# Moving weight loads between stages of a transformer block, and a split from GpSimd to VectorE

**Profiler page.** How to read it: one execution, slowest core, us unless ns; L and a number is a source line. 1 busy time by engine, 2 the same in 40 slices (tenths; PEclk the granted TensorE clock), 3 DMA queues, 4 the chain that set the end, 5 groups by cost and what they waited for, 6 DMA issues and landing times.

```text
span 1338.4 us, 14416 instructions; the slowest of 8 cores (1326.5 to 1338.4 us)
## 1 busy us (share of the span) xinstructions
PE 1125.3 (84%) x5438; PEld 822.2 (61%) x5438; DVE 1030.7 (77%) x1233; ACT 668.6 (50%) x855; POOL 45.5 (3%) x56
## 2 busy tenths in 40 slices
PE   0476669799989997899999886998999998898987
PEld 0355557687767776788877675756555654544443
DVE  0678869867886876678777677588899998889797
ACT  3622236646445363422323123376777866667666
POOL 2011110000000000000001000000000000000000
PEclk9687779999999998899999788998999999999999
DMA  9798952747666554456748997699999999999995
GB/s 269 223 283 267 290 166 86 192 121 215 166 161 192 190 170 129 155 178 206 233 136 243 281 284 250 213 313 319 327 331 328 335 328 337 329 327 335 326 340 193
DMA packets 149254, 326.82 MB, mean 244 GB/s; under 512 B 6098, under 2 KB 61570, under 8 KB 142974
## 3 DMA queue, kind: packets, MB, share of 16 engines
q1 hardware_dynamic: 146560, 316.06, 74.2%
q0 software_dynamic: 2016, 5.60, 2.6%
q10 hardware_dynamic: 608, 4.23, 1.0%
HBM read 325.31 MB, written 0.56 MB: 243 GB/s over the span
## 4 chain that ended last, share of the span: by engine, by line
PE 34%; DMA 30%; DVE 24%; ACT 5%; issue 4%; SPq 3%; POOL 0%; DVEq 0%; ACTq 0%
DVE w_lo L1520 9%; DMA raw<-w_ada 7%; DMA raw<-w_up 6%; DVE ada_one L1560 4%; DMA raw_ffn<-w_up 4%; PE acc L588 4%; PE acc L590 4%; PE acc L592 4%; DMA raw<-w_in 4%; SPq L517 3%; PE G L618 3%; DMA raw_ffn<-w_down 2%; DVE gate L1560 2%; PE nbG L826 2%; ACT w_hi L1073 2%
## 5 line engine op out<-in xcount | busy, mean ns | idle before, releaser
L1073 ACT ACTIVATE w_hi<-raw 128x1024 fp32r<-128x1024 f32 x164 | 167.9, 1052 | 165.0 <-DMA raw<-w_in 136.5
L1520 DVE TENSOR_TENSOR w_lo<-raw,w_hi 128x1024 fp32r<-128x1024 f32 x164 | 197.9, 1222 | 42.9 <-ACT w_hi L1073 42.3
L1520 DVE TENSOR_TENSOR w_lo<-raw_ffn,w_hi 128x1024 fp32r<-128x1024 f32 x176 | 209.7, 1219 | 26.6 <-ACT w_hi L1073 26.1
L1073 ACT ACTIVATE w_hi<-raw_ffn 128x1024 fp32r<-128x1024 f32 x176 | 180.2, 1054 | 70.6 <-DMA raw_ffn<-w_up 27.6
L588 PE MATMUL acc<-x_hi,w_hi 128*128 128x512 f32 x416 | 174.8, 420 | 9.3 <-DVE w_lo L1520 8.9
L590 PE MATMUL acc<-x_lo,w_hi 128*128 128x512 f32 x416 | 173.9, 418 | 0.0
L592 PE MATMUL acc<-x_hi,w_lo 128*128 128x512 f32 x416 | 172.1, 414 | 0.0
L1560 DVE SCALAR_TENSOR_TENSOR ada_one<-raw,cond,ada_one 128x1024 f32<-128x1024 f32 x97 | 124.4, 1282 | 22.8 <-DMA raw<-w_ada 20.1
L588 PEld LDWEIGHTS acc<-x_hi,w_hi 128*128 128x128 f32 x416 | 82.6, 199 | 27.7 <-issue 12.0
L1047 PE MATMUL G<-w_hi,hid 128*128 128x512 f32 x176 | 79.0, 449 | 18.7 <-DVE w_lo L1520 18.4
L592 PEld LDWEIGHTS acc<-x_hi,w_lo 128*128 128x128 f32 x416 | 82.5, 198 | 15.4
(11 more groups left out here) (384 smaller groups left out, 2062.4 us busy)
## 6 DMA issues: line engine op xcount, KB each, us to landing
raw<-w_ada SPq DMA_DIRECT2D x62, 1024.0 KB, 6.9
raw_ffn<-w_up SPq DMA_DIRECT2D x52, 1024.0 KB, 23.3
raw<-w_in SPq DMA_DIRECT2D x49, 1024.0 KB, 7.7
raw_ffn<-w_down SPq DMA_DIRECT2D x26, 1024.0 KB, 28.6
raw<-w_up SPq DMA_DIRECT2D x20, 1024.0 KB, 23.1
kv<-w_ada SPq DMA_DIRECT2D x32, 512.0 KB, 10.9
raw<-w_ada SPq DMA_DIRECT2D x24, 512.0 KB, 11.3
raw_ffn<-w_out SPq DMA_DIRECT2D x10, 1024.0 KB, 16.9
```

The lines of the kernel that those rows point to most:

```text
L1073: A(part_at(w_hi, part), src_of(part), ACT.Copy).then_inc(S["hi_ready"], 1)
L1520: TT(part_at(w_lo, part), src_of(part), part_at(w_hi, part).bitcast(F32), ALU.subtract)\
```

**Timings so far.**

- median of 3 runs: 1333.31 us
- the profiled execution itself: 1340.17 us
- its span, slowest core: 1338.4 us
- TensorE, VectorE, ScalarE busy: 84%, 77%, 50% of the span
- HBM read: 325.31 MB, 243 GB/s over the span
- DMA share, steps five to eight (571 to 690 us): 0.44 to 0.76
- DMA share, attention's first group (737 to 791 us): 0.89 to 0.96
- DMA share, channel mixer (from 1000 us): 0.95
- the chain's wait for a `w_in` load in phase two, at 249.78 us: 7.76 us

**Reference program.**

```python
def reference(x, c, w_ada, b_ada, ..., w_in, ..., w_out, ..., w_up, ..., w_down):
    cond = jax.nn.silu(c)
    mod = jnp.einsum("bd,de->be", cond, w_ada[l]) + b_ada[l]     # 2048 x 12288
    sh_m, sc_m, ga_m, sh_f, sc_f, ga_f = jnp.split(mod, 6, axis=-1)
    h = modulate(rms_norm(x, norm_mix_pre[l]), sh_m, sc_m)        # 512 x 2048
    proj = h @ w_in            # heads of attention: fq, fk, fv; of the delta rule: q, k, v; gates
    o_a = rms_norm(forgetting_attention(...))                     # 8 heads x 128
    o_b = rms_norm(gated_delta_rule(...)) * silu(gate)            # 8 heads x 128, chunks
    y = concat([o_a, o_b]) @ w_out
    x = x + ga_m * rms_norm(y)
    h = modulate(rms_norm(x), sh_f, sc_f)
    x = x + ga_f * rms_norm(conv_ffn(h, w_up, ..., w_down))       # 2048 -> 2 x 5632 -> 2048
```

**Change tried.** Four edits. Eight `w_ada` loads move from attention's units to steps five to eight (each step takes 8 instead of 6). `x_lo` is computed by VectorE inside its order of phase one instead of by GpSimd. The first ten loads of phase two have five places instead of four. The eleventh `w_ada` group adds up in another buffer than the tenth and twelfth.

```diff
-ADA_BEHIND = [0] * 9 + [2, 2] * 4 + [3, 3] * 4 + [4, 4, 4, 4, 3, 3, 2]
+ADA_BEHIND = [0] * 9 + [2, 2] * 4 + [4, 4] * 4 + [3, 3] + [2] * 5
...
-    A_ORDER += [("mods", _q), ("shift", 4 * _q), ("lo", 3 * _q), ("shift", 4 * _q + 1)]
     _next = [("ada", n) for n in range(8 * _q + 8, 8 * _q + 16)] if _q < 3 else []
-    A_ORDER += _next[:1] + [("shift", 4 * _q + 2), ("lo", 3 * _q + 1), ("shift", 4 * _q + 3)]
-    A_ORDER += _next[1:2] + [("lo", 3 * _q + 2)] + _next[2:]
+    A_ORDER += [("mods", _q), ("shift", 4 * _q), ("shift", 4 * _q + 1), ("x_lo", 4 * _q), ("lo", 3 * _q)]
+    A_ORDER += [("shift", 4 * _q + 2), ("x_lo", 4 * _q + 1), ("shift", 4 * _q + 3), ("x_lo", 4 * _q + 2)]
+    A_ORDER += _next[:1] + [("x_lo", 4 * _q + 3), ("lo", 3 * _q + 1)] + _next[1:2] + [("lo", 3 * _q + 2)] + _next[2:]
...
-    _free = (0, 1, 2, 7, 8, 9, 10) if _at < N_PHASE_A else (0, 1, 2, 10) if _at < N_KV_SLOT_END else (0, 1, 2)
+    _free = (0, 1, 2, 7, 8, 9, 10) if _at < N_PHASE_A else (0, 1, 2, 9, 10) if _at < N_PHASE_A + 10 else (0, 1, 2, 10) if _at < N_KV_SLOT_END else (0, 1, 2)
...
-    elif _at < N_PHASE_A + 4:
+    elif _at < N_PHASE_A + 5:
...
-        ada_acc = [one_, gate_, one_, gate_, one_, one_, two_, one_, two_, one_, one_, one_]
+        ada_acc = [one_, gate_, one_, gate_, one_, one_, two_, one_, two_, one_, two_, one_]
...
-            for k in range(KB):
-                pool.wait_ge(S["h_hi_done"], k + 1)
-                TT(xs(x_lo, k), xs(xnT, k), xs(x_hi, k).bitcast(F32), ALU.subtract).then_inc(S["h_ready"], 1)
-
...
+                elif kind == "x_lo":
+                    v.wait_ge(S["h_hi_done"], n + 1)
+                    TT(xs(x_lo, n), xs(xnT, n), xs(x_hi, n).bitcast(F32), ALU.subtract).then_inc(S["h_ready"], 1)
```

**Effect.** New time over old: 1.0337, so slower.

The changed kernel takes 1377.84 us (median of 5 runs, 1375.01 to 1379.15), the kernel before 1333.31 us beside it: a ratio of 1.0337, 95% interval 1.0319 to 1.0355. It is 44.5 us slower. Lines behind `x_lo` stand four lower in the new file (`ada` is L1556 instead of L1560, `lo` L1516 instead of L1520), those of VectorE's later stages one lower.

A forecast was written before the change was run, and what follows sets the result against it. The prediction took loads to set attention's pace before, TensorE and chains between engines after, and late w_in loads to hold steps five to eight. Sum: 1333 + 38 lost - 25 gained = 1346 us, range 1318 to 1368 us.

The forecast's parts named there:

- The main cause: Steps five to eight: places come round in VectorE's order, so w_in loads are released later; about 44 us with attention's start.
- the first load: Steps five to eight: a step's next first w_in load lands near 628, not 618.85; 6 to 8 us in three steps.
- attention's start: Start of attention: the same later release of the first w_in load costs some 7 us.
- the second load: Steps five to eight: second w_in load released later holds ScalarE's copy for level five, some 4 us in each of four steps.
- the waits partly overlap: Late w_in loads in the steps and at attention's start: of about 44 us only 38 counted.
- The leftovers: Background items a step leaves over: the first is the sixth w_ada load, releasing the next first w_in load; no cost given.
- Attention's gain: Attention: heads with three loads instead of five take 14.5 us, not 18; four heads and lighter units give back about 17 us.
- the accumulator: Attention: the separate accumulator gives back some 2 us.
- x's low halves on VectorE: Phase one: sixteen more subtractions on VectorE, but the shift takes 0.74 us alone, not 1.77 beside GpSimd; 2 us gained.
- the fifth place: Phase two: a fifth place for loads takes perhaps 4 of the 7.76 us of its wait.
- The other side: Steps five to eight: TensorE's queued products hide most late loads, ending near 1316 us; faster by over 0.5% had 0.23.

**Why the prediction was right in direction and wrong in size.**

The prediction was 1346 us, slower, with 1318 to 1368 as its range. The time was 1377.84 us: 44.5 us lost, where 13 were forecast.

**The main cause** was named in the prediction, and the runs show it: steps five to eight of the delta rule took 264.8 us instead of 201.3 on the slowest cores, most of it because their `w_in` loads came late. In these steps the two `w_in` loads share three places with the `w_ada` loads and start only when VectorE has consumed the load three before them. With eight instead of six `w_ada` loads in a step, both start later against the triangular solve, and ScalarE, which takes its instructions in order, waits for them ahead of instructions that the triangular solve needs. With the same loads taken earlier in each step, the kernel took 0.9929 of the time before instead of 1.0337. With only ScalarE's two roundings moved, each behind an instruction that the solve needs, it took 0.9996, and of the 66.4 us that these steps had lost as a mean of the eight cores, 44.9 came back. The rival cause, that a step has no room for two more loads in any order, falls with the kernel that takes them earlier: the same 39.5 us of VectorE's work in a step fitted into 50.1 us instead of 63.9.

**The step that failed is the size of the steps' loss.** The prediction had 21 us for the first load in three steps, 7 us at attention's start and 16 us for the second load in four, and then took 38 of these 44 us, "as the waits partly overlap". The trace has 63.5 us in the steps and 11.5 us ahead of attention's logits, 75 us in all. Where the 37 us between them lie:

- The second load: 4 us a step in the prediction. With it rounded one level later, alone, the kernel gained 2.3%, some 31 us, nearly 8 us a step. The hold itself was sized well in step seven, where the copy for level five came 4.2 us late. What was left out is what follows: around and behind the wait TensorE's granted clock was 0.69 for 11 us. And the steps were not alike: TensorE's own wait for this copy was 7.80 us in step five, 3.58 and 3.44 in six and seven, 5.36 in eight (1.71 in step five and none in the others before).
- The first load: 6 to 8 us a step. From the end of VectorE's work of the old step to the new step's first product with TensorE's transpose it went from 6.0 to 15.5 us in step seven, so 9.5 us, and TensorE's clock was 0.50 for 6 us behind it. The load took 7.90 us to land instead of 6.3, with a DMA share of 1.02 meanwhile.
- The leftovers, VectorE's background instructions that a step leaves to the next: six of 8.0 us instead of two of 2.6 us stand ahead of the solve. The prediction used them only as the place where the load is released and gave them no price. With ScalarE's rounding of the first load moved behind the solve's exponential, 16 us came back of an expected 32, as these instructions still stood ahead of the solve. With both roundings moved, TensorE still waited 4.33, 4.33 and 3.85 us for them in steps six to eight.
- The low halves of the second load: two more `ada` instructions stand ahead of them in VectorE's order, and TensorE waited 2.50 us for one of them in each of steps five to seven. The prediction has no term for this. The wait stayed with both roundings moved and went when VectorE took the same work earlier in the step.
- The overlap: there was none to speak of. Moving the two roundings singly took 14.7 and 30.2 us off the steps, moving both took 44.9 (means of the eight cores).
- Attention's start: 7 us in the prediction, 11.5 in the trace. Its load took 12.0 us from its start to its rounding, where the prediction had 6.3 for a first load.

**Attention's gain was too small as well,** and this made up for part. The prediction had 17 us for four heads at 14.5 us instead of 18 and the lighter units beside them, and some 2 for the accumulator; from the first logits to the sum behind the output projection the trace has 32.7 us less. The units that had taken 18.1 us took 13.4, 14.2 and 11.0 us. Eight loads fewer at the 3.6 us that the prediction itself gave a load would be 28.8 us, an estimate that it did not make. In that stretch TensorE was idle for 9 us instead of 26 and busy for 155 us instead of 172; its granted clock was 0.93 to 1.00 in eight stretches from 796 to 960 us, where four of the stretches of 15 to 18 us before had 0.66 to 0.81. The prediction has no term for the clock; how the gain divides between it and the loads, and what the accumulator alone is worth, was not tried.

**Phase one and two:** 6 us were predicted from x's low halves on VectorE and the fifth place. These parts without the move took 0.9990 of the time before (0.9978 to 1.0001), so 1 us. The shift that took 1.77 us beside GpSimd is back at 0.74 us, as predicted, and the subtractions take VectorE 0.69 us each. In the changed kernel's trace the fourth round of phase one begins 3.4 us earlier (180.49 instead of 183.89), but only 1.5 us are left at step five (slowest cores).

**The other side,** that TensorE's queued products hide the late loads, did not come: TensorE stood idle for 8.81 us ahead of the transpose that waited in step seven, and the products queued behind it began only at 656.71, after the transpose (655.94).

**What to carry to other kernels.**

When loads share a few buffers in turn, adding loads of one kind delays those of another: count through the order of consumption which instruction now releases each load, and what an in-order engine has waiting behind the wait for it. The Trainium skill, "Perfetto Trace Analysis", Identifying Performance Opportunities, says that bubbles that repeat can mean that buffers ran out for the next tile. Here TensorE's wait behind the first load came back in steps six to eight (9.02, 8.81, 8.92 us) and that behind the second in all four; with the number of places unchanged, both went but for 4.22 and 1.00 us in steps five and six when the loads were consumed earlier, so it was the order in which the places came free. Price such a wait with what follows it too: the lower clock, and the work that the wait had hidden.

**What was not expected of the hardware.**

A wait of 8.81 us of TensorE cost more than its length: behind it the matmuls of 512 columns started 0.43 us apart, at a granted clock of 0.50 for 6 us, against 0.23 us afterwards. And with 5.2 us more of VectorE's work in each of steps five to eight, a step could still be only 50.1 us long at 218 GB/s, against 43.0 us at 200 GB/s before: the changed kernel's 63.9 us for the same work came of the order of its waits, not of VectorE's busy share.
